# Stick-breaking attention: the weights as a product of two exponentials instead of one exponential of a sum made in PSUM

**Profiler page.** One profiled execution on the slowest core, in us unless ns is written; L12 is line 12 of the kernel. 1 busy time (PEld: TensorE's weight loads), 2 busy tenths in 40 slices (PEclk: granted clock), 3 DMA queues, 4 the chain that ended last, 5 costly groups with the idle time before them and its releaser, 6 DMA issues.

```text
span 1752.2 us, 25114 instructions
## 1 busy us (share of the span) xinstructions
PE 1699.3 (97%) x9514; PEld 1456.4 (83%) x9514; DVE 1398.4 (80%) x1202; ACT 1131.7 (65%) x974; POOL 138.0 (8%) x148
## 2 busy tenths in 40 slices
PE   9999999999899998999989999989999899999999
PEld 8889999998688876888768887778887698789998
DVE  7576445656899998889999889998899879868775
ACT  6444443564577777777777777777777655856553
POOL 7200000000010000000000000000000018600000
PEclk9999999999999999999999999999999999999999
DMA  7446565542699999998999999999989944326561
GB/s 254 160 147 216 169 210 162 185 165 73 235 393 393 327 395 390 379 371 321 393 395 391 372 342 365 394 388 377 380 321 394 356 138 145 121 85 208 175 206 49
DMA packets 244644, 479.23 MB, mean 274 GB/s; under 512 B 11792, under 2 KB 80170, under 8 KB 244538
## 3 DMA queue, kind: packets, MB, share of 16 engines
q1 hardware_dynamic: 243673, 476.43, 75.5%
q10 hardware_dynamic: 864, 1.31, 0.2%
HBM read 476.66 MB, written 1.05 MB: 273 GB/s over the span
## 4 chain that ended last, share of the span: by engine, by line
PE 66%; DVE 12%; DMA 10%; issue 5%; ACT 4%; POOL 2%; DVEq 0%; SPq 0%; ACTq 0%; POOLq 0%
PE bank L2209 18%; PE bank L2211 18%; PE bank L2210 18%; DMA arena<-in_moe_w_gate 8%; DVE wl L1685 7%; DMA arena<-in_moe_w_down 3%; ACT wh L1114 2%; PE bank L2328 1%; PE bank L2336 1%; PE bank L2329 1%; PE bank L2665 1%; POOL arena L889 1%; PE bank L2728 1%; POOL arena L888 1%; DVE h L1852 1%
## 5 line engine op out<-in xcount | busy, mean ns | idle before, releaser
L1685 DVE TENSOR_TENSOR wl<-raw,wh 128x2048 fp32r<-128x2048 f32 x224 | 512.1, 2297 | 64.7 <-ACT wh L1114 63.7
L1114 ACT ACTIVATE wh<-raw 128x2048 fp32r<-128x2048 f32 x224 | 428.6, 1917 | 126.9 <-PE bank L2211 68.0
L2209 PE MATMUL bank<-wh,xhl 128*128 128x512 f32 x776 | 310.0, 399 | 12.9 <-DVE wl L1685 12.0
L451 DVE TENSOR_TENSOR wl<-raw,wh 128x2048 fp32r<-128x2048 f32 x112 | 254.9, 2292 | 66.3 <-ACT wh L444 64.4
L2211 PE MATMUL bank<-wh,xhl 128*128 128x512 f32 x776 | 303.4, 391 | 0.0
L2210 PE MATMUL bank<-wl,xhl 128*128 128x512 f32 x776 | 303.0, 391 | 0.0
L2209 PE MATMUL bank<-xhl,wh 128*128 128x256 f32 x944 | 268.0, 284 | 0.2 <-DVE wl L451 0.2
L2211 PE MATMUL bank<-xhl,wl 128*128 128x256 f32 x944 | 267.1, 283 | 0.0
L2210 PE MATMUL bank<-xhl,wh 128*128 128x256 f32 x944 | 267.1, 283 | 0.0
L1685 DVE TENSOR_TENSOR wl<-arena,wh 128x2048 fp32r<-128x2048 f32 x112 | 255.3, 2286 | 7.4 <-ACT wh L1114 5.8
L1114 ACT ACTIVATE wh<-arena 128x2048 fp32r<-128x2048 f32 x112 | 214.3, 1918 | 53.0 <-PE bank L2211 26.8
(11 more groups left out here) (485 smaller groups left out, 2495.1 us busy)
## 6 DMA issues: line engine op xcount, KB each, us to landing
raw<-in_moe_w_up SPq DMA_DIRECT2D x112, 1024.0 KB, 8.3
arena<-in_moe_w_gate SPq DMA_DIRECT2D x96, 1024.0 KB, 8.0
raw<-in_moe_w_down SPq DMA_DIRECT2D x96, 1024.0 KB, 8.2
raw<-in_w_up SPq DMA_DIRECT2D x22, 1024.0 KB, 5.4
raw<-in_moe_w_gate SPq DMA_DIRECT2D x16, 1024.0 KB, 7.7
arena<-in_moe_w_down SPq DMA_DIRECT2D x16, 1024.0 KB, 9.4
raw<-in_gla_w_in SPq DMA_DIRECT2D x12, 1024.0 KB, 7.6
raw<-in_w_in SPq DMA_DIRECT2D x12, 1024.0 KB, 7.0
```

The source lines that it names most:

```text
L451: V.tensor_tensor(wl[:, i % NW, :], raw[:, i % NR, :], wh[:, i % NW, :].bitcast(F32), ALU.subtract).then_inc(lo_of[i][0], 1)
L1114: V.activation(wh[:, s, :], src, ACT.Copy).then_inc(sg("hi_moe"), 1)
L1685: V.tensor_tensor(wl[:, s, :], moe_raw(c)[0], wh[:, s, :].bitcast(F32), ALU.subtract).then_inc(lo_moe, 1)
L2209: T.matmul(o, xh, yh, start=first, stop=False)
```

**Timings so far.**

- Time, median of 3 runs: 1758.1 us (1757.39 to 1758.87)
- The profiled execution's own time: 1753.91 us
- Span of the profile: 1752.2 us
- TensorE busy (matmul): 1699.3 us, 97%
- VectorE busy: 1398.4 us, 80%
- ScalarE busy: 1131.7 us, 65%
- Chain that ended last: TensorE 66%, VectorE 12%, DMA 10%, issue 5%, ScalarE 4%

**Reference program.**

```python
z = jnp.einsum('bhtd,bhsd->bhts', qb, kb).astype(jnp.float32) * scale
causal = s_idx < t_idx
log_beta = jax.nn.log_sigmoid(z)
log_keep = jnp.where(causal, jax.nn.log_sigmoid(-z), 0.0)
log_stay = lax.cumsum(log_keep, axis=3, reverse=True) - log_keep
w = jnp.where(causal, jnp.exp(log_beta + log_stay), 0.0)
outs.append(jnp.einsum('bhts,bhsd->bhtd', w.astype(vb.dtype), vb))
```

**Modification.**

`sU` keeps the log-beta only until ScalarE turns it into the beta itself, in place, by an exponential of its own for each head (`beta`). VectorE then masks the beta (`beta_causal`), one head behind the loop that makes the log-beta and the log-keep. TensorE no longer multiplies with the identity, and two triangular products become one over all 384 columns (five products a head become two). The exponential of the sums goes to `sE`, and the weights are the product of `sU` and `sE` over 384 columns, where before two of the three blocks were masked.

```diff
+            def beta(hd):
+
+                act.wait_ge(sg("sb_keep"), hd + 1)
+                A(V.activation(sU[:, hd, :], sU[:, hd, :], ACT.Exp), "sb_ln")
+
+            beta(0)
             for hd in range(SH):
-
-                A(V.activation(sU[:, hd, :], see(act, ("stay", hd))[:, 0:384], ACT.Exp), frees=("stay", hd))
+                if hd + 1 < SH:
+                    beta(hd + 1)
+                A(V.activation(sE[:, hd, :], see(act, ("stay", hd))[:, 0:384], ACT.Exp), frees=("stay", hd))
...
+            def beta_causal(hd):
+                dve.wait_ge(sg("sb_ln"), SH // 2 + hd + 1)
+                C(V.tensor_tensor(two(sU[:, hd, :]), two(sU[:, hd, :]), before3[:, 0::2, :], ALU.mult))
+
             def weights(hd):
                 gone(dve, ("stay", hd))
-                C(V.tensor_tensor(two(sU[:, hd, :]), two(sU[:, hd, :]), before3[:, 0::2, :], ALU.mult), "sb_wm")
+                C(V.tensor_tensor(sU[:, hd, :], sU[:, hd, :], sE[:, hd, :], ALU.mult), "sb_wm")
...
                 C(V.tensor_tensor(two(sT[:, hd, :]), two(sT[:, hd, :]), before3[:, 0::2, :], ALU.mult), "sb_keep")
+                if hd:
+                    beta_causal(hd - 1)
             for hd in range(SH):
                 weights(hd)
+                if hd == 0:
+                    beta_causal(SH - 1)
...
                 pe.wait_ge(sg("sb_keep"), hd + 1)
                 ps = take(("stay", hd))
-                T.matmul(ps[:, 0:384], ident[:, :], sU[:, hd, :], start=True, stop=False)
-                T.matmul(ps[:, 0:P], nafter[:, :], sT[:, hd, 0:P], start=False, stop=False)
-                T.matmul(ps[:, P:S], nafter[:, :], sT[:, hd, P:S], start=False, stop=False)
-                T.matmul(ps[:, P:S], nones, sT[:, hd, S:384], start=False, stop=False)
-                done(T.matmul(ps[:, S:384], nafter[:, :], sT[:, hd, S:384], start=False, stop=True), ("stay", hd))
+                T.matmul(ps[:, 0:384], nafter[:, :], sT[:, hd, :], start=True, stop=False)
+                done(T.matmul(ps[:, P:S], nones, sT[:, hd, S:384], start=False, stop=True), ("stay", hd))
```

**Forecast.** The prediction took TensorE to bound the stage before, with VectorE delaying the projection after the change. From 1758.1 us, 7.4 us for that delay and 1 us for TensorE's clock gave 1766.5 us, range 1763 to 1771.

**Effect.** Change in run time: +0.47%.

| | before | after |
|---|---|---|
| Time, median of 6 runs | 1757.76 us (1756.99 to 1758.87) | 1766.6 us (1762.22 to 1767.51) |
| Ratio after to before | | 1.0047 (95% interval 1.0036 to 1.0059) |
| The profiled execution's own time | 1753.91 us | 1766.17 us |
| Span of the profile | 1752.2 us | 1764.4 us |
| TensorE busy | 1699.3 us | 1702.4 us |

The change made the kernel slower, by 8.8 us between the medians.

A forecast was written before the change was run, and what follows sets the result against it.

The forecast's parts named there:

- VectorE's sum: In the stage, VectorE goes on near 393.0 us, ends its heads at 406.1 and the last weight near 411.3, instead of 402.5.
- the copies and the split behind it: Behind the last weight, two copies of 0.69 us and a split of about that size precede the projection, near 413.4 us.
- The delay passed on: Behind the stage, router and expert loads hang on its end, so little of the 7.4 us delay should be absorbed.
- 1 us for TensorE's clock in mid-stage: TensorE idles about 5 us in mid-stage and its clock falls: 1 us added, up to 5 with value products at half speed.
- TensorE's bound: Before the change, TensorE bounds the stage: the chain of waits stays on it until the output projection starts at 406.04 us.
- the strongest way to a faster kernel: VectorE keeps pace in the stage, so the removed products save their full 5.2 us, to 1752.9 us; chance of faster 0.03.
- the 0.65 us that the prediction took off the logarithms: ScalarE's logarithms, which ended at 393.16 us, end some 0.65 us earlier by the saving on the first head's sums.

**Why the prediction was right, and where a step of it missed.**

**The main cause.** VectorE became the engine that sets the stage's length, by a wait and by work of its own. The stage, from VectorE's first operation on the first head to the projection's first low-part product, grew from 23.70 to 31.60 us. Four parts add up to the 7.90 us, each as the difference of two kernels' stages, by one profiled execution of each:

| Part | Measured by | us |
|---|---|---|
| VectorE's wait for the first beta, in mid-loop | masks moved behind the loop: 31.60 to 26.78 | +4.82 |
| Eight masks of the betas | masks left out as well: 26.78 to 23.12 | +3.66 |
| The rest that the change adds (wider weights, exponentials of the betas), without the masks | the kernel before with TensorE's part of the change alone, 22.37, to 23.12 | +0.75 |
| The removed and merged products | that part alone: 23.70 to 22.37 | -1.33 |

The first term is the longest wait itself: VectorE's pause ahead of the loop's later heads was 5.87 us with the masks in the loop and 1.05 us with them behind it, a difference of 4.82. VectorE takes its operations in program order, and the first mask stood ahead of the third head. It needed ScalarE's first exponential of a beta, which stood behind all the logarithms. So the third and fourth head, for which all else was ready, waited too: with the masks behind the loop the third head begins 0.04 us behind the second. In that kernel VectorE's 1.05 us stand ahead of the fifth head and go to the logarithms, as they also did before the change, when this wait was 1.72 us.

**VectorE's sum held.** The prediction let VectorE go on near 393.0, end its heads at 406.1 and its weights at 411.3; the trace shows 393.38, 406.43 and 411.63, all from a stage that began 0.23 us later. The projection was expected 7.4 us later and began at 413.95 instead of 406.04. Counted from the stage's start, the last weight came 0.1 us later than forecast, and the copies and the split behind it took 2.3 us where 2.1 were put down. The operations kept the lengths that they had before: a head with its mask took 2.11 us, where 1.64 and 0.46 were taken from the kernel before. In the Trainium skill, the page "VectorE: DVE Perf Modes", section on the TRN2 errata, gives (N + 151) / 0.96 ns for an fp32 addition of two tensors, as measured at N of 512 and 2048. Carried over to this kernel's fp32 multiplications, it makes an estimated 424 ns for 256 columns and 557 ns for 384, and this case's trace agrees with 425 ns for a mask and 558 ns for the weights of a head.

**The delay passed on, as forecast.** The router and the experts hang on this stage, and the lag of 8.13 us at its end was still 8.12 us when the rows for the experts were gathered and 9.29 us at the first wait for an expert's weights, with 1.6 us added on the way by the gather itself (below). The whole kernel took 1766.6 us against a forecast of 1766.5 us.

**The step that missed: 1 us for TensorE's clock in mid-stage.** The clock did fall there: TensorE stood idle for 5.31 us, and in the window from 396 to 400 us the granted clock was 0.50, the lower of its two levels, 1.2 GHz. But the sums of a head, which took 2.08 us at that level (395.51 to 397.59) and 1.13 us at the higher one (401.82 to 402.95), still just fitted into VectorE's 2.11 us a head, and the clock was back at 1.00 before the value products began at 407.16. With the idle time filled by repeated products the clock stayed at 1.00 and the stage took the same 31.60 us. The 1 us was not earned where it was put.

That the total fitted to 0.1 us all the same is in part luck. It comes from two terms that were not forecast: 0.5 us more in the stage (7.90 against 7.4), and a second fall of the clock, at the gather of the experts' rows, where 32 products took 5.44 us instead of 3.81 and the granted clock was 0.57 from 448 to 452 us, against 1.00 over the same products before. The medians differ by 8.8 us; the forecast had 8.4, on a starting time that was 0.3 us higher. Why the clock fell there is open: it came in the changed kernel and again, with 5.38 us, where TensorE's idle time in mid-stage was filled and the clock held, so that idle time does not explain it. Each kernel has one profiled execution, so whether it falls there every time is not known.

**TensorE's bound was thinner than the prediction took it to be.** The prediction took TensorE as the bound of the stage and priced the removed identity products, as the strongest way to a faster kernel, at 5.2 us. Made alone, TensorE's part of the change shortened the stage by 1.33 us, and the time by a ratio of 0.9991 (0.9981 to 1.0000). Before, VectorE's last log-keep ended at 398.82 us and TensorE's sums, as the chain of waits shows them, at 400.68, 1.9 us behind. With the products removed they still ended 1.2 us behind the last log-keep, which gives half of the 1.33 us. The other half came as the log-keeps themselves ended 0.66 us earlier: the first head's shorter sums let the next scores, and the logarithms made of them, start sooner. This is the 0.65 us that the prediction took off the logarithms for the same reason. A chain of waits that lies wholly on one engine says which engine ended last, not by how much.

**What to carry to other kernels.**

Before taking work off the engine on the chain, look at when its last input came and what must still follow it. Here TensorE's sums ended 1.9 us behind VectorE's last log-keep, and 1.2 us of that stayed with the last head's own sums, so only 0.7 us could be had there, not 5.2. More comes only as far as the same work also stood ahead of that input, here another 0.66 us. Work that is moved to another engine should be counted there in full, and its place in that engine's program order checked against the latest thing that it waits for. An operation that waits for the end of another engine's queue belongs behind everything that could run meanwhile; here that alone was 4.8 of 7.9 us.

**What the runs showed of the hardware.**

A halved TensorE clock can be free. From 396 to 400 us the granted clock was 0.50 and TensorE looked busy for 3.94 of 4 us, but holding the clock at 1.00 with useless products changed the stage by nothing. A busy share taken at the lower clock did not make TensorE the bound here. The page "TensorE: Matmul & The Clock Gate" of the Trainium skill, in Part 1 ("The HAM clock gate"), section "What's actually happening", states that the clock takes two levels, 1.2 and 2.4 GHz; the 0.70 and 0.95 of the windows ahead of it and behind it (392 to 396 and 400 to 404 us) are, going by that, means over windows in which the level changed, and the 0.50 there and the 1.00 with the idle time filled agree.

The clock's second fall came with the same products ahead of it as in the kernel before. These are the gathers of three kernels on the timeline, first before, then after, then with the idle time filled:

```profile
439.83 3.81 PE L2654 MATMUL bank<-arena_r,xn 128*128 128x128 f32 x32 [0.60 <-DVE arena L1741]
```

```profile
447.95 5.44 PE L2666 MATMUL bank<-arena_r,xn 128*128 128x128 f32 x32 [0.60 <-DVE arena L1756]
```

```profile
447.51 5.38 PE L2670 MATMUL bank<-arena_r,xn 128*128 128x128 f32 x32 [0.60 <-DVE arena L1756]
```

In the other three (the masks behind the loop, no masks, and the kernel before with TensorE's part of the change alone) it took 3.81 us, as before. It is worth 1.6 us, and no run here isolates its cause.
